# Moving the split of the attention outputs behind the next scores' softmax, on ScalarE and VectorE

## What was changed

In turn `n` of the attention loop, ScalarE now takes the exponential of unit `n` before it casts the output of unit `n-4`, and VectorE now takes the maximum of unit `n` and normalizes unit `n-1` before it subtracts for that output. TensorE's order is the same.

```diff
             for n in range(N_UNIT + 4):
+                if n < N_UNIT:
+                    exp_scores(n)
                 if n >= 4 and out_at(n - 4) is not None:
                     round_out(out_at(n - 4))
-                if n < N_UNIT:
-                    exp_scores(n)
                 if 2 <= n < N_UNIT + 2:
                     place_probs(n - 2)
                 if n < N_UNIT and piece_at(n) in ACT_PIECE:
@@ -1507,12 +1507,12 @@
                 if (0, t) in DVE_PIECE:
                     take_piece(0, t)
             for n in range(N_UNIT + 4):
-                if n >= 4 and out_at(n - 4) is not None:
-                    split_out(out_at(n - 4))
                 if n < N_UNIT:
                     max_scores(n)
                 if 1 <= n < N_UNIT + 1:
                     norm_probs(n - 1)
+                if n >= 4 and out_at(n - 4) is not None:
+                    split_out(out_at(n - 4))
                 if n < N_UNIT and piece_at(n) in DVE_PIECE:
                     take_piece(*piece_at(n))
```

## What the kernel has to compute

```python
def mla_scores(q_lat, q_pe, ckv, kpe):
    s = jnp.einsum('bqhc,bkc->bhqk', q_lat, ckv) + jnp.einsum('bqhr,bkr->bhqk', q_pe, kpe)
    return s.astype(jnp.float32) * MLA_SCALE

    def attend(args):
        ql, qp, qpos_b = args
        s = mla_scores(ql, qp, ckv, kpe)
        s = jnp.where(kpos[None, :] <= qpos_b[:, None], s, -jnp.inf)
        p = jax.nn.softmax(s, axis=-1).astype(ckv.dtype)
        return jnp.einsum('bhqk,bkc->bqhc', p, ckv)
```

## Where the time went without the edit

| | |
|---|---|
| median of 3 runs | 1502.23 us (1499.77 to 1502.65) |
| profiled execution, its own time | 1502.65 us |
| span of the profile | 1501.0 us |
| TensorE busy (matmul) | 1422.6 us, 95% |
| VectorE busy | 694.4 us, 46% |
| ScalarE busy | 509.2 us, 34% |
| GpSimd busy | 307.7 us, 21% |
| attention stage | about 84 to 244 us of the span |
| mean granted TensorE clock | 0.98 of full speed |

### One profiled run, no edit

The page is one execution under the profiler, slowest core; times in us unless marked ns, Lnnn a source line. Parts: engine busy times, 40 slices in busy tenths (PEclk is TensorE's granted clock), DMA queues, the critical chain, the costliest instruction groups (busy, mean ns, idle before and its releaser), DMA issues.

```text
span 1501.0 us, 28963 instructions
## 1 busy us (share of the span) xinstructions
PE 1422.6 (95%) x11605; PEld 1297.3 (86%) x11605; DVE 694.4 (46%) x1128; ACT 509.2 (34%) x965; POOL 307.7 (21%) x268
## 2 busy tenths in 40 slices
PE   8989997899999999999998999999989999999997
PEld 7656665689899999999997778889879999999996
DVE  5456676424633433434356444444454343343434
ACT  5355552334421212212244324343452121221223
POOL 2210014110420502405301000001033050240530
PEclk9999998899999999999999999999989999999998
DMA  8400013222232222222214133222222223222321
GB/s 244 113 7 1 1 49 85 75 85 57 78 92 84 84 84 84 84 84 85 88 54 130 46 105 114 71 88 85 57 70 85 84 84 98 85 84 85 89 66 60
DMA packets 203905, 120.27 MB, mean 80 GB/s; under 512 B 13990, under 2 KB 199616, under 8 KB 203808
## 3 DMA queue, kind: packets, MB, share of 16 engines
q1 hardware_dynamic: 197776, 104.74, 24.2%
q0 software_dynamic: 6032, 14.17, 2.9%
HBM read 111.30 MB, written 7.59 MB: 79 GB/s over the span
## 4 chain that ended last, share of the span: by engine, by line
PE 87%; DVE 6%; ACT 4%; issue 2%; DMA 1%; SPq 0%; DVEq 0%; ACTq 0%
PE ps L1864 61%; PE ps L1927 7%; PE ps L2084 1%; PE ps L2120 1%; PE ps L2067 1%; PE ps L2243 1%; PE ps L2178 1%; PE ps L2103 1%; ACT w_hi L819 1%; PE ps L1888 1%; PE ps L2261 1%; DVE w_lo L1292 1%; DVE stat L1473 1%; DVE qT L1465 1%; PE ps L1905 1%
## 5 line engine op out<-in xcount | busy, mean ns | idle before, releaser
L819 ACT CAST w_hi<-w_raw 128x1024 fp32r<-128x1024 f32 x172 | 180.2, 1049 | 685.1 <-PE ps L1864 658.8
L1864 PE MATMUL ps<-act_hi,w_hi 128*128 128x280 f32 (+1 forms) x1408 | 298.9, 294 | 8.9 <-DVE relu L1612 5.2
L1864 PE MATMUL ps<-act_hi,w_lo 128*128 128x280 f32 (+1 forms) x1408 | 295.9, 292 | 0.0
L1864 PE MATMUL ps<-act_lo,w_hi 128*128 128x280 f32 (+1 forms) x1408 | 295.0, 291 | 0.0
L1292 DVE TENSOR_TENSOR w_lo<-w_raw,w_hi 128x1024 fp32r<-128x1024 f32 x172 | 255.2, 1486 | 76.7 <-ACT w_hi L819 76.6
L1864 PEld LDWEIGHTS ps<-act_hi,w_hi 128*128 128x128 f32 x1408 | 224.5, 190 | 15.3 <-issue 14.2
L1864 PEld LDWEIGHTS ps<-act_hi,w_lo 128*128 128x128 f32 x1408 | 224.7, 190 | 0.0
L1864 PEld LDWEIGHTS ps<-act_lo,w_hi 128*128 128x128 f32 x1408 | 224.0, 190 | 0.0
L1864 PE MATMUL ps<-h_hi,w_lo 128*128 128x280 f32 (+1 forms) x928 | 193.6, 290 | 0.0
L1864 PE MATMUL ps<-h_hi,w_hi 128*128 128x280 f32 (+1 forms) x928 | 192.9, 289 | 0.0
L1864 PE MATMUL ps<-h_lo,w_hi 128*128 128x280 f32 (+1 forms) x928 | 192.8, 289 | 0.0
(11 more groups left out here) (328 smaller groups left out, 1901.8 us busy)
## 6 DMA issues: line engine op xcount, KB each, us to landing
w_raw<-in_mlp_w_up_dram SPq DMA_DIRECT2D x64, 512.0 KB, 4.1
w_raw<-in_mlp_w_down_dram SPq DMA_DIRECT2D x64, 512.0 KB, 3.8
w_raw<-in_gla_w_in_dram SPq DMA_DIRECT2D x24, 512.0 KB, 3.8
pg_ckv<-in_cache_ckv_dram SPq DMA_DIRECT2D x64, 128.0 KB, 2.4
w_raw<-in_mla_w_o_dram SPq DMA_DIRECT2D x8, 512.0 KB, 4.1
sts<-in_state_gla_dram POOLq DMA_DIRECT2D x4, 1024.0 KB, 6.3
out_dram<-sts POOLq DMA_DIRECT2D x4, 1024.0 KB, 5.1
w_raw<-in_gla_w_o_dram SPq DMA_DIRECT2D x8, 512.0 KB, 3.8
```

The lines of the kernel that those rows point to most:

```text
L819: nc.scalar.copy(w_hi[slot(g)][:], w_raw[raw_slot(g)][:]).then_inc(w_rounded, 1)
L1864: last = nc.tensor.matmul(out[:, h, 0:n], w[:, c, :], a[:, c, t0 + n * h:t0 + n * h + n], start=(c == 0 and k == 0), stop=(c == DC - 1 and ...
```

## Measured

Run time went up by 0.55%.

| | before | after |
|---|---|---|
| median (9 runs each) | 1503.05 us | 1510.45 us |
| range | 1499.77 to 1505.45 | 1507.1 to 1515.31 |
| span of the profile | 1501.0 us | 1511.5 us |
| ratio, 95% interval | | 1.0055 (1.0040 to 1.0072) |

The change makes the kernel slower by 0.55%, about 8.3 us (6.0 to 10.8). That is slower, as forecast, but about twice the 4 us forecast.

What follows compares the result with a forecast made beforehand. The prediction took TensorE to bound the attention stage, busy 141.75 of 153 us. Its terms, 6.7 + 0.7 - 2 = +5.4 us at most, were taken as +4 us: 1506 us, between 1500.5 and 1510.5.

Steps and rivals of the forecast that it cites:

- the delay of the query and key pieces: On VectorE in the attention stage: the delayed subtraction pushes the query pieces by about 0.25 us in three pairs, 0.7 us.
- The main cause: Third unit of every pair but the first: the 16-column output product waits for the previous output's later split, 6.7 us lost.
- The gain: Attention stage: earlier reductions shorten TensorE's waits for normalized probabilities, 5.4 us in 11 waits; 2 us counted back.
- Other waits absorb some: Attention stage: other waits absorb some of a late product, so +4 us is taken instead of +5.4 us at most.
- its own sum of 5.4 us: Attention stage: late product plus query-piece delay less the gain, 6.7 + 0.7 - 2 = +5.4 us at most.

## Afterwards

### Why the prediction was wrong in size

The change moved the split of an attention output (cast on ScalarE, subtraction on VectorE) behind the next scores' reduction and exponential. The prediction was slower by about 4 us, 1506 us; measured were 1510.45 us against 1503.05 us, ratio 1.0055, 8.3 us. The direction was right, the size half. Two terms failed: the delay of the query and key pieces, which it put too low, and TensorE's clock, which it left out.

**The main cause was named and sized right.** It said that the 16-column output product, in the third unit of seven of the eight head pairs, must wait for the split of the output before it, at 1.0, 0.7 and 1.6 us, 6.7 us in all. The trace after shows 1.05, 0.58 and 1.57 us, 6.5 us in all. This order in the third unit is what makes the kernel slower: with the new order in that unit alone the kernel took 1511.64 us (ratio 1.0054), and with the old order back in that unit alone 1503.8 us (ratio 1.0008). That the first of these loses as much as the whole change does is because the rest of the change nearly cancels: 3 us lost at the pieces, about 2 us gained.

**The query and key pieces were mis-sized: 0.7 us forecast, 3.0 us measured.** The prediction said that the late subtraction pushes the pieces by 0.25 us in three pairs. That is what VectorE's new order alone does: with the cast left early, two pieces start 0.28 us later in each of three pairs, 0.8 us in all, and the kernel took 1502.11 us (ratio 0.9993). But the subtraction also waits for the cast, which now stands behind an exponential, and everything behind it on VectorE waits with it. In the changed kernel TensorE waits 0.40 us for the rope work and 0.61 us for `qT` in each of three pairs, (0.40 + 0.61) x 3 = 3.0 us. ScalarE and VectorE execute their instructions in program order: "ACT/DVE are strict FIFO", says the Trainium skill, TensorE: Matmul & The Clock Gate, in the section Architectural detail: the array is 16× 32×32, not 1× 128×128. The trace agrees: the rope multiplication starts at 149.57 us, behind the subtraction at 149.36 us, though its input was there at about 148.6 us and VectorE stood idle for 0.40 us until the cast was done.

**The gain was sized right, 2 us.** It counted on shorter waits of TensorE for normalized probabilities. With the new order only in units 7 and 0, where nothing waits for the output, the kernel took 1500.78 us against 1502.45 us, ratio 0.9986, or 2.1 us, and 1.8 us less up to the last 16-column product that the prediction counted. In the changed kernel the waits for probabilities fell by more, 3.1 us up to there: four of 0.50 us and three of 0.27 us went, and one of 0.50 us fell to 0.24 us. But the three of 0.27 us didn't go by the earlier reductions: with the new order in the third unit alone they were gone too, and with the old order back there they stood at 0.31 us.

**"Other waits absorb some" was right in kind and counted too high.** The prediction took its own sum of 5.4 us down to 4 us with that. Those three waits, 0.8 us, are what the late product absorbed. Up to the last of those products the waits come to 6.46 + 3.03 - 3.07 = 6.4 us, and the stage had grown by 7.34 us there. A wait isn't worth exactly its length: the 2.26 us of waits that went with the new order in units 7 and 0 alone gave back 1.80 us, and the new order in the third unit alone, with 6.46 us of new waits and 0.81 us fewer old ones, cost 6.20 us. These two differences make the remaining 0.9 us; why it is so is not shown. TensorE bounds the stage (141.75 of 153 us busy before), so what it stands still is time.

**The clock was left out: nothing forecast, 3.6 us in the profile.** From the last of those products to the end of the stage the changed kernel took 21.29 us against 17.65 us. TensorE's granted clock was at 0.50 from about 237 to 243 us, inside the last pair; before, it fell at about 242 us, when the pair was nearly over. With the new order in the third unit alone, the work behind that product and its order are those of the kernel before. It took 21.37 us against 17.65 us: TensorE was busy 18.61 us instead of 13.64 us at a granted clock of 0.68 instead of 0.97, and idle 2.76 us instead of 4.01 us. The slower clock thus costs 5.0 us of busy time, and the waits there are 1.3 us shorter, from one profile each. In the changed kernel it is the same: 17.96 us busy at 0.72. The Trainium skill, TensorE: Matmul & The Clock Gate, What's actually happening, says that the clock is either 1.2 or 2.4 GHz and follows how busy TensorE has been recently. The rows agree: the granted clock stands at 0.50 or 1.00 in rows without a change in them, and ahead of the stretch at 0.50 stands a row with a wait in it (0.43 of 2.00 us busy at 232 to 234 us).

What stays open is the clock's share in the median. In the profile after, the parts are 7.34 us up to the last product, 3.64 us in the rest of the last pair, 0.21 us ahead of the stage and -0.7 us behind it, 10.5 us; the ratio of all runs gives 8.3 us (6.0 to 10.8), which the 7.34 us alone would fit too. The old order in the last pair's third unit alone left 6.0 us of the loss by the ratio, the new order there alone made 2.5 us, where the wait itself is 1.6 us; neither separates the clock from the spread of the runs. The mean granted clock of whole runs points to a share: its median was 0.979 in the five runs with the new order in the third unit alone, against 0.981 in 26 runs of the kernel before. As an estimate, 0.002 of 1503 us is 3 us, with 1.5 us to either side for the rounding to thousandths. Giving the 16-column output a place of its own, so that its product need not wait, wasn't tried. All of PSUM's banks are in use in this loop, and the Trainium skill, PSUM — Partial Sum Buffer, PSUM bank collisions raise a hardware error, states that two engines may not touch the same bank and 32-partition quadrant at once even in other columns; no run here shows that.

### What to carry to other kernels

Before moving an operation back in an engine's program order, follow what waits for it, and then what stands behind it on its engine when it itself has to wait for another engine's moved operation: here the second kind cost 3.0 us, of which 0.7 us was forecast. Move it only in those turns where no consumer is due; the same reordering was 0.14% faster in two of nine units and 0.55% slower in all. On an engine that is 93% busy (141.75 of 153 us), count a new wait nearly in full, and look for a slower clock on top.

### What the hardware showed that I had not expected

Some waits of 1.05 to 1.57 us on TensorE were followed by stretches at half its clock, in which two score matmuls of 256 columns took 1.21 us instead of 0.70 us. Where they fell differed: from about 237 us in the profile of the changed kernel, and at 107 to 111 us in that of the kernel with one unit put back, though both have the same wait of 1.05 us there.
